# A phase change rearranged: Wz's request, z blocks of block 1, first exponents, masks, constants and loads

## The chip, the cores and the metric

The kernel runs on all eight cores of one Trainium2 chip. Each core works on one of eight new streams of 4096 frames and on four of the 32 short continuations of 64 frames; no core waits for another. The metric is device time in microseconds (us) of the slowest core.

## The reference

One layer, then a final RMSNorm. An input projection feeds two token mixers whose outputs go through one output projection, with a plain residual add:

```python
h = rms_norm(x, norm_in_w) @ w_in
u, v, g, z, xbc, dt_raw = jnp.split(h, SPLITS, axis=-1)
a_out, vn = gmlp_branch(u, v, g, ...)          # u * (W_s LN(v) + b) * silu(g), chunks of 128
b_out, h_last, new_conv = mamba_branch(z, xbc, dt_raw, ...)
y = x + jnp.concatenate([a_out, b_out], axis=-1) @ w_out
```

The mamba branch runs a causal convolution of width 4 and SiLU over xBC, then a state-space scan with 16 heads of 64 in two groups with a state of 128, evaluated in chunks of 64 frames. Within a chunk `y_diag` takes C times B, a decay mask and x; `y_off` takes C and the state carried in. After that come the skip `x * d_skip` and RMSNorm(y * silu(z)). Outputs are y, the scan's and the convolution's final states and the normalised v rows of the continuations.

## The kernel before

The 4352 frames of a core are 34 tiles of 128 (32 of the stream, 2 of continuations) and 9 blocks of four tiles (block 8 has two). Work has two phases, and every engine's program is an order written out by hand, with semaphores between engines.

**Phase 1** (`pool_project`, `act_project`, `dve_project`, `pe_project`, `sp_project`) goes over blocks m and, in each, over eight heads h. TensorE computes a block of Wx, Wg and Wu by xT (L661) into four PSUM banks used in turn, the spatial gate (L702), and the next block's v (L632, L633). ScalarE moves conv inputs out (L791, L799), makes silu(g) (L814) and the convolution's silu (L807) into one of three buffers `actb`, which SP stores to `actd`. VectorE does the convolution's three steps (L973), ug (L1006) and mx (L1013). POOL multiplies both into aT (L1108), which SP stores to `atd`, and has side work: the carried conv columns, xhat, the v rows of the continuations (`ov`, L1116 to L1120), the constants of the decay matmuls (`rows_const(0)` and `rows_const(1)`, L1067 to L1070), and the load of Wz. Wz lies in the space of Wv, so the profile calls it Wv; its request (L1112) waits for the last v step of all (`v_full`, `dt_full`). In block 8 TensorE also makes the eight z blocks of block 0 (`z_first`, L673), two per head from head 2 on, which need Wz.

**Phase 2** (`pool_scan`, `act_scan`, `dve_scan`, `pe_scan`, `sp_scan`) goes over tiles t. TensorE computes the decay matmuls (L1476), whose exponent ScalarE takes (`lexp`, L1636) into Mt; C by B (`cb`, L1465), which VectorE copies out (`cb_mask`, L1721) and multiplies into Mt (`m_half`, L1727); y_diag and y_off (`inner`, L1487, L1497), which VectorE joins (`y_mid`, L1704, L1708); skip and transpose (`turn`, L1510, L1513), to which VectorE multiplies silu(z) (`b_half`, L1716); the chunk's state (`state`, L1523); and the output projection of the tile before (`out_a`, L1554, `out_b`, L1563). Each tile t with 4 <= t < 32 also makes two of the next block's eight z blocks (`z_block`, L1455), which ScalarE turns into silu(z) (`silu_z`, L1630). The eight z blocks of block 1 are made ahead of tile 0. All of TensorE's steps are in one queue: what stands behind a waiting step waits too.

SP issues loads and stores in one queue (q1): `sp_half(f)` brings xBC and its transpose for two tiles (L1186, L1187) into `half[f % 2]`; `sp_rfl(t)` brings decay rows (L1196), `sp_rows(f)` further ones, `sp_aT` the aT of two tiles (L1852), XR the residual (L1867). POOL's own loads (Wz, Wo at L1833, in four requests of 1 MB) are a second queue (q0). `first_phase_over(e)` makes an engine wait until all of phase 1's results have landed, as phase 2 uses their space again; the aT store of block 8's last head is the last of them. The exponent of the chunk decays (cdp, cds, ead, wdec) is signalled by `dec_ready`.

Of the kernel before, what the change touches and what calls it, by code (L numbers as in the profile page):

```python
# [68 lines left out]
def build_nc():  # L69
# [51 lines left out]
    with es:  # L121
# [906 lines left out]
        def pool_project():  # L1028
# [44 lines left out]
            for m in range(NB):  # L1073
                T = ntok(m)
                for h in range(8):
                    if m == 7 and h == 3:
                        rows_const(0)
                    if m == 0 and h in (0, 2):
                        c = 2 + h // 2
                        pool.wait_ge(pe_pro, 7 if c == 2 else 9)  # L1080
                        wload(ld_wg[c], Wg, OG, c)
                        wload(ld_wu[c], Wu, OU, c)
                        wload(ld_wx[c], Wx, OX, c)
# [24 lines left out]
                    aT_ready.inc(nc.gpsimd.tensor_tensor(out=aTr[h % 4][:, 0:T], in0=mx[:, h % 2, 0:T], in1=ug[h % 2][:, 0:T], op=ALU.mult))  # L1108
                    if m == 7 and h == 6:
                        pool.wait_ge(v_full, 34)  # L1110
                        pool.wait_ge(dt_full, 9)
                        ld_wz.inc(nc.gpsimd.dma_start(out=Wz, in_=w3[:, :, OZ:OZ + 1024]))  # L1112
                    if m == 8 and h in (1, 3):
# [6 lines left out]
                        ov_ready.inc(nc.gpsimd.tensor_tensor(out=VS[:, i, :], in0=VS[:, i, :], in1=VS[:, 3, :], op=ALU.add))  # L1120

            rows_const(1)

# [75 lines left out]
        def sp_project():  # L1199
# [54 lines left out]
            for m in range(NB):  # L1254
                for h in range(8):
# [61 lines left out]
                    if len(chs(m, h)) == 2 and 12 * m + chs(m, h)[0] > 0:  # L1317
                        st_c(12 * m + chs(m, h)[0] - 1)
                    if m == 8 and h in (3, 5):
                        i = h // 4  # L1320
                        sp.wait_ge(ov_ready, i + 1)
                        st_ov.inc(nc.sync.dma_start(out=ov_s[i * 128:i * 128 + 128, :], in_=VS[:, i, :]))
            for p in (10, 11):
                st_c(96 + p)
            st_a(8, 7)
            sp_half(1)

# [106 lines left out]
        def h_add(n, g):  # L1434
            return 2 * n + 2 + g

        def pe_scan():
# [64 lines left out]
            def turn(t, g):  # L1502

                f, r = t // 2, t % 2
                tk = slice(128 * r, 128 * r + 128)
                pe.wait_ge(diag_set, 1)
                pe.wait_ge(ydd_ready, 2 * t + g + 1)
                for q in range(4):
                    k = 4 * g + q
                    nc.tensor.matmul(R2[:, q * 128:(q + 1) * 128], lhsT=diagD[:, k, :], rhs=xbc[f % 2][:, k, tk], start=(q == 0), stop=False,  # L1510
                                     skip_group_check=True)
                for q in range(4):
                    ins = nc.tensor.matmul(R2[:, q * 128:(q + 1) * 128], lhsT=yb[g][:, q * 128:(q + 1) * 128], rhs=identB[:], start=False, stop=(q == 3),  # L1513
                                           skip_group_check=True)
                yT_full.inc(ins)
                read_Y[0] = (b_ready, 2 * t + g + 1)
# [60 lines left out]
            cb(0, 0)  # L1577
            for zb in range(4):
                z_block(1, zb, (P, O)[zb // 2], (read_P, read_O)[zb // 2], zb % 2)
            cb(1, 0)  # L1580
            decay(0, 0, 1)
            for zb in range(4):
                z_block(1, 4 + zb, (P, O)[zb // 2], (read_P, read_O)[zb // 2], zb % 2)
            for g in range(1, 4):
                decay(0, g, (g + 1) % 2)
            for t in range(35):
                if t + 1 < 34:
                    decay(t + 1, 0, 1)
                if t < 34:
                    inner(t, 0)  # L1590
                if t + 1 < 34:
                    decay(t + 1, 1, 0)
# [5 lines left out]
                if t < 34:  # L1598
                    turn(t, 0)
                if 4 <= t < 32:  # L1600
                    z_block(t // 4 + 1, 2 * (t % 4), P, read_P, 0)
                    z_block(t // 4 + 1, 2 * (t % 4) + 1, P, read_P, 1)
# [22 lines left out]
        def act_scan():  # L1625
# [12 lines left out]
            def state_copy(t):  # L1638

                for g in range(2):  # L1640
                    act.wait_ge(h_done, 1 if t == 0 else h_add(t - 1, g))
                    if t > 0:
                        act.wait_ge(yo_full, 2 * (t - 1) + g + 1)
                    hTb_ready.inc(nc.scalar.copy(out=hTb[:, g * 512:(g + 1) * 512], in_=hTf[:, g * 512:(g + 1) * 512]))  # L1644
# [23 lines left out]
            for q in range(2):  # L1668
                act.wait_ge(st_h[q], 16 * 13)
            for zb in range(8):  # L1670
                silu_z(1, zb, (R0, MO)[zb // 2 % 2])
            first_phase_over(act)
            for g in range(4):
                lexp(0, g)
            act.wait_ge(warg_ready, 9)
            nc.scalar.activation(out=cdp[:], in_=cdp[:], func=AF.Exp)
            nc.scalar.activation(out=cds[:], in_=cds[:], func=AF.Exp)
            nc.scalar.activation(out=ead[:], in_=ead[:], func=AF.Exp)
            dec_ready.inc(nc.scalar.activation(out=wdec[:], in_=wdec[:], func=AF.Exp))
            state_copy(0)  # L1680
            for t in range(36):
# [3 lines left out]
                if t >= 2:  # L1685
                    final(t - 2)
                if 4 <= t < 32:
                    silu_z(t // 4 + 1, 2 * (t % 4), R0)
                    silu_z(t // 4 + 1, 2 * (t % 4) + 1, R0)
                if 1 <= t < 35:  # L1690
                    rstd2(t - 1)
                if t + 1 < 32:
                    state_copy(t + 1)
                if t == 31:
                    state_turned()

        def dve_scan():
# [61 lines left out]
            first_phase_over(dve)  # L1759
            h_done.inc(nc.vector.memset(hTf[:], 0.0))  # L1760
            for j in range(8):
                ins = nc.vector.tensor_scalar(out=diagD[:, j, :], in0=identF[:], scalar1=dsk_pp[:, j:j + 1], scalar2=None, op0=ALU.mult)
            diag_set.inc(ins)
            cb_mask(0)
            cb_mask(1)
            m_half(0, 0)
            m_half(0, 1)
            for t in range(35):
# [25 lines left out]
        def pool_scan():  # L1794
            def x_decayed(t):
                f, r = t // 2, t % 2
                pool.wait_ge(ld_half[f % 2], 32 * (f // 2 + 1))
                pool.wait_ge(dec_ready, 1)
                pool.wait_ge(st_full, 2 * (t - 1) if t >= 2 else 0)
# [3 lines left out]
            def state_decay(t):  # L1803
                for n, _ in states(t):
                    if n < 32:
                        pool.wait_ge(hTb_ready, 2 * n + 2)
                        H, cd = v3(hTf[:], 64), cdp[:, t, :].unsqueeze(2).to_broadcast([128, 16, 64])
                    else:
                        pool.wait_ge(ld_ss[t - 32], 32)
                        H, cd = SS[n - 32], cdj[:, n - 32, :].unsqueeze(2).to_broadcast([128, 8, 128])  # L1810
                    hdec_ready.inc(nc.gpsimd.tensor_tensor(out=H, in0=H, in1=cd, op=ALU.mult))  # L1811

            def sample_decays():

                pool.wait_ge(dec_ready, 1)
                for a in range(2):
# [37 lines left out]
        def sp_scan():  # L1854
# [14 lines left out]
            sp_aT(0)  # L1869
            sp_xr(0)  # L1870
            for t in range(37):
                if t % 2 == 0 and 2 <= t < 32:
# [83 lines left out]
```

## Time and profile before

| | us |
|---|---|
| median of 3 runs | 1182.89 (1182.06 to 1185.63) |
| the profiled execution | 1195.81 |
| its span, core 7 (the slowest) | 1194.8 |
| spans of the other cores | 1176.8 to 1189.4 |
| TensorE busy | 1095.5 (92%) |
| VectorE busy | 871.0 (73%) |
| ScalarE busy | 687.9 (58%) |
| POOL busy | 461.4 (39%) |
| chain that ended last, by engine | TensorE 72%, ScalarE 8%, DMA 7%, VectorE 6%, issue 6% |

Stamps in the rows below are microseconds from the start of the span of core 7, where no other core is named. Lines (L661) are those of the kernel before. The chain that ended last goes back from the last instruction to whatever released each step, so time that stands on it is time of the kernel.

### The profile page before, as it was taken

To read this page: it belongs to the slowest core of one execution; us is meant where nothing else is said; L and a number is where in the kernel's file an instruction comes from. 1 tells how busy PE (TensorE), PEld (TensorE's weight loads), DVE (VectorE), ACT (ScalarE), POOL (GpSimd) and SP (SyncE) were. 2 spreads that over 40 slices of the span, in tenths; PEclk is the share of its full clock that TensorE was granted. 3 is DMA by queue.
4 is the path that set the end of the run, shared out by engine and by line. 5 is a ranking of instruction groups with operands and counts; after the bars stand their busy time and mean duration, and the time that the engine had idled before them with its cause. 6 is when DMAs were issued, how large, how long until landed. Compare 5 with 4: busy or idle time off the path is not lost.

```text
span 1194.8 us, 22833 instructions; the slowest of 8 cores (1176.8 to 1194.8 us)
## 1 busy us (share of the span) xinstructions
PE 1095.5 (92%) x6792; PEld 562.8 (47%) x6792; DVE 871.0 (73%) x1354; ACT 687.9 (58%) x1201; POOL 461.4 (39%) x352
## 2 busy tenths in 40 slices
PE   4957989999999999999995968999999999999986
PEld 3423444444444444444443624555555555555553
DVE  3464688887878888887876638767787777678884
ACT  5345474646355564646462544677777777776743
POOL 4302242423314242423533244444444554454562
PEclk9978899999999999999997988999999999999999
DMA  7999545454745564452657386666565867665643
GB/s 225 188 176 174 162 103 163 112 163 114 169 142 131 158 151 149 79 165 62 148 131 149 106 256 185 182 169 165 164 185 153 212 177 205 166 177 160 204 141 125
DMA packets 214341, 189.44 MB, mean 159 GB/s; under 512 B 87209, under 2 KB 188637, under 8 KB 212014
## 3 DMA queue, kind: packets, MB, share of 16 engines
q1 hardware_dynamic: 197214, 171.21, 51.7%
q0 software_dynamic: 17008, 16.78, 9.9%
q8 instruction: 58, 0.95, 0.3%
q14 instruction: 61, 0.50, 0.2%
HBM read 114.26 MB, written 70.41 MB: 155 GB/s over the span
## 4 chain that ended last, share of the span: by engine, by line
PE 72%; ACT 8%; DMA 7%; DVE 6%; issue 6%; SPq 1%; POOL 1%; ACTq 0%; DVEq 0%; POOLq 0%
PE R L661 22%; PE MO L1563 10%; PE MO L1554 9%; PE R L1455 7%; PE R L632 5%; PE R L633 4%; DMA xT<-hd 3%; PE R L1476 2%; DMA Wv<-w_in 2%; DVE acc L973 2%; PE R L673 1%; PE R L1487 1%; PE R L1497 1%; PE R L1510 1%; PE R L1523 1%
## 5 line engine op out<-in xcount | busy, mean ns | idle before, releaser
L973 DVE SCALAR_TENSOR_TENSOR acc<-raw,cst,acc 128x512 f32<-128x512 bf16 (+1 forms) x324 | 288.3, 891 | 82.8 <-ACT raw L799 39.5
L1108 POOL TENSOR_TENSOR aTr<-mx,ug 128x512 bf16<-128x512 f32 (+1 forms) x72 | 91.7, 1273 | 338.2 <-DVE mx L1013 338.2
L661 PE MATMUL R<-xT,Wx 128*128 128x512 bf16 (+1 forms) x864 | 197.2, 374 | 7.8 <-ACT raw L799 5.3
L791 ACT ACTIVATE acc<-R,cst 128x512 f32<-128x512 f32 (+1 forms) x108 | 81.5, 754 | 125.8 <-PE R L661 124.7
L661 PE MATMUL R<-xT,Wg 128*128 128x512 bf16 (+1 forms) x576 | 134.9, 379 | 2.9 <-DVE VagA L900 1.7
L661 PE MATMUL R<-xT,Wu 128*128 128x512 bf16 (+1 forms) x576 | 131.7, 372 | 0.0
L1554 PE MATMUL MO<-Wo,aT 128*128 128x512 bf16 x544 | 130.1, 383 | 0.7 <-DVE XR L1740 0.7
L1563 PE MATMUL MO<-Wo,bT 128*128 128x512 bf16 x544 | 126.8, 379 | 0.0
L661 PEld LDWEIGHTS R<-xT,Wx 128*128 128x128 bf16 x864 | 80.6, 99 | 88.0 <-issue 16.5
L1847 POOL TENSOR_TENSOR XR<-XR,nf_bc 128x1024 f32<-128x1024 f32 x34 | 80.2, 2360 | 106.7 <-ACT XR L1660 106.7
L1811 POOL TENSOR_TENSOR hTf<-hTf,cdp 128x1024 f32<-128x1024 f32 x32 | 60.9, 1902 | 146.0 <-ACT hTb L1644 146.0
L632 PE MATMUL R<-Wv,xT 128*128 128x512 bf16 x272 | 103.4, 380 | 5.5 <-DMA xT<-hd 5.1
L1636 ACT ACTIVATE Mt<-R 128x512 bf16<-128x512 f32 x136 | 77.1, 596 | 54.1 <-PE R L1476 50.8
L633 PE MATMUL R<-Wv,xT 128*128 128x512 bf16 x272 | 103.7, 381 | 0.0
L1455 PE MATMUL R<-xT,Wv 128*128 128x512 bf16 (+1 forms) x480 | 101.7, 365 | 0.0
L1704 DVE TENSOR_TENSOR ye<-R,ead 128x512 f32<-128x512 f32 x68 | 46.9, 690 | 74.3 <-PE R L1497 74.3
L772 ACT COPY VS<-R 128x1024 f32<-128x1024 f32 x34 | 34.3, 1015 | 94.4 <-PE R L633 94.4
L661 PEld LDWEIGHTS R<-xT,Wg 128*128 128x128 bf16 x576 | 56.7, 101 | 65.9 <-issue 12.3
L661 PEld LDWEIGHTS R<-xT,Wu 128*128 128x128 bf16 x576 | 57.0, 99 | 63.1 <-issue 6.2
L1554 PEld LDWEIGHTS MO<-Wo,aT 128*128 128x128 bf16 x544 | 53.3, 99 | 62.1 <-issue 4.1
L1727 DVE TENSOR_TENSOR Mt<-Mt,CBm 128x1024 bf16<-128x1024 bf16 x68 | 68.3, 1004 | 11.4 <-ACT Mt L1636 11.4
L1563 PEld LDWEIGHTS MO<-Wo,bT 128*128 128x128 bf16 x544 | 50.3, 98 | 48.6
(251 smaller groups left out, 1944.0 us busy)
## 6 DMA issues: line engine op xcount, KB each, us to landing
XF<-xp SPq DMA_DIRECT2D x32, 512.0 KB, 5.7
XR<-xp SPq DMA_DIRECT2D x32, 512.0 KB, 4.8
yp<-XR SPq DMA_DIRECT2D x32, 512.0 KB, 5.0
actd<-actb SPq DMA_DIRECT2D x96, 128.0 KB, 2.2
aT<-atd SPq DMA_DIRECT2D x17, 512.0 KB, 5.5
xtd<-xT SPq DMA_DIRECT2D x8, 1024.0 KB, 7.1
atd<-aTr SPq DMA_DIRECT2D x64, 128.0 KB, 4.3
xT<-xtd SPq DMA_DIRECT2D x8, 1024.0 KB, 6.4
```

The costliest lines, as they stand in the source:

```text
L632: nc.tensor.matmul(P[:, 0:512], lhsT=lh, rhs=Wv[:, kk, 0:512], start=(kk == 0), stop=(kk == 7))
L633: ins = nc.tensor.matmul(P[:, 512:1024], lhsT=lh, rhs=Wv[:, kk, 512:1024], start=(kk == 0), stop=(kk == 7))
L661: ins = nc.tensor.matmul(P[:, 0:T], lhsT=W[:, kk, c * 128:(c + 1) * 128], rhs=X[:, kk, 0:T], start=(kk == 0), stop=(kk == 7))
L791: nc.scalar.activation(out=acc[:, p % 3, 0:T], in_=P, func=AF.Identity, scale=cwb[:, p, 3:4], bias=cwb[:, p, 4:5])
L973: ins = nc.vector.scalar_tensor_tensor(out=A, in0=src, scalar=cwb[:, p, k:k + 1], in1=A, op0=ALU.mult, op1=ALU.add)
L1108: aT_ready.inc(nc.gpsimd.tensor_tensor(out=aTr[h % 4][:, 0:T], in0=mx[:, h % 2, 0:T], in1=ug[h % 2][:, 0:T], op=ALU.mult))
L1455: ins = nc.tensor.matmul(B[b][:, 0:T], lhsT=Wz[:, k, zb * 128:(zb + 1) * 128], rhs=xT[xb][:, k, 0:T], start=(k == 0), stop=(k == 7))
L1554: ins = nc.tensor.matmul(O[c], lhsT=aT[f % 2][:, k, 128 * r:128 * r + 128], rhs=Wo[:, k, c * 512:(c + 1) * 512], start=(k == 0), stop=(k = ...
L1563: ins = nc.tensor.matmul(O[c], lhsT=bT[t % 2][:, k, :], rhs=Wo[:, 8 + k, c * 512:(c + 1) * 512], start=(k == 0), stop=(k == 7))
L1636: L_ready.inc(nc.scalar.activation(out=Mt[t % 2][:, 512 * g:512 * g + 512], in_=R1[:, b * 512:b * 512 + 512], func=AF.Exp))
L1727: M_ready.inc(nc.vector.tensor_tensor(out=M3, in0=M3, in1=CBm[t % 2][:, g:g + 1, :].to_broadcast([128, 8, 128]), op=ALU.mult))
L1847: fin_ready.inc(nc.gpsimd.tensor_tensor(out=XR[(t - 2) % 3][:], in0=XR[(t - 2) % 3][:], in1=nf_bc[:], op=ALU.mult))
```

## The change

- POOL's request for Wz moves from behind aT of head 6 of block 7 to behind aT of head 3.
- The second store of v rows is issued at head 4 instead of 5 of block 8; `rows_const(1)` runs before head 6 of block 8 instead of after phase 1.
- `sp_half(1)` moves from the end of phase 1 to behind `first_phase_over`, aT(0) and XR(0).
- Of block 1's z blocks, 0 to 3 stay ahead of tile 0, with the decay matmuls of tile 0 between them; 4 to 7 move to tiles 2 and 3. Silu of blocks 2 and 3 is taken at the end of tile 0. `cb(1, 0)` moves into tile 0.
- ScalarE takes ead and wdec between the exponents of tile 0, cds and cdp last; `dec_ready` is now counted in three steps.
- VectorE masks CB of tile 0 first, zeroes hTb itself, makes diagD in two halves and masks tile 1's CB after M. The zeroing of hTf is POOL's, in place of tile 0's product, and ScalarE's first copy of the state is gone.

```diff
@@
+                    if m == 8 and h == 6:
+                        rows_const(1)
@@
-                    if m == 7 and h == 6:
+                    if m == 7 and h == 3:
                         pool.wait_ge(v_full, 34)
                         pool.wait_ge(dt_full, 9)
                         ld_wz.inc(nc.gpsimd.dma_start(out=Wz, in_=w3[:, :, OZ:OZ + 1024]))
@@
-            rows_const(1)
@@
-                    if m == 8 and h in (3, 5):
-                        i = h // 4
+                    if m == 8 and h in (3, 4):
+                        i = h - 3
                         sp.wait_ge(ov_ready, i + 1)
@@
             st_a(8, 7)
-            sp_half(1)
@@
         def h_add(n, g):
-            return 2 * n + 2 + g
+            return 2 * n + 1 + g
@@
-                pe.wait_ge(diag_set, 1)
+                pe.wait_ge(diag_set, g + 1)
@@
             cb(0, 0)
-            for zb in range(4):
-                z_block(1, zb, (P, O)[zb // 2], (read_P, read_O)[zb // 2], zb % 2)
-            cb(1, 0)
             decay(0, 0, 1)
-            for zb in range(4):
-                z_block(1, 4 + zb, (P, O)[zb // 2], (read_P, read_O)[zb // 2], zb % 2)
-            for g in range(1, 4):
-                decay(0, g, (g + 1) % 2)
+            for zb in range(2):
+                z_block(1, zb, P, read_P, zb)
+            decay(0, 1, 0)
+            for zb in range(2):
+                z_block(1, 2 + zb, O, read_O, zb)
+            decay(0, 2, 1)
+            decay(0, 3, 0)
@@
                     inner(t, 0)
+                if t == 0:
+                    cb(1, 0)
@@
-                if 4 <= t < 32:
+                if 2 <= t < 32:
                     z_block(t // 4 + 1, 2 * (t % 4), P, read_P, 0)
@@
-            for zb in range(8):
-                silu_z(1, zb, (R0, MO)[zb // 2 % 2])
+            for zb in range(2):
+                silu_z(1, zb, R0)
             first_phase_over(act)
-            for g in range(4):
-                lexp(0, g)
+            lexp(0, 0)
+            lexp(0, 1)
             act.wait_ge(warg_ready, 9)
-            nc.scalar.activation(out=cdp[:], in_=cdp[:], func=AF.Exp)
+            dec_ready.inc(nc.scalar.activation(out=ead[:], in_=ead[:], func=AF.Exp))
+            dec_ready.inc(nc.scalar.activation(out=wdec[:], in_=wdec[:], func=AF.Exp))
+            lexp(0, 2)
+            lexp(0, 3)
             nc.scalar.activation(out=cds[:], in_=cds[:], func=AF.Exp)
-            nc.scalar.activation(out=ead[:], in_=ead[:], func=AF.Exp)
-            dec_ready.inc(nc.scalar.activation(out=wdec[:], in_=wdec[:], func=AF.Exp))
-            state_copy(0)
+            dec_ready.inc(nc.scalar.activation(out=cdp[:], in_=cdp[:], func=AF.Exp))
@@
                     state_copy(t + 1)
+                if t == 0:
+                    silu_z(1, 2, MO)
+                    silu_z(1, 3, MO)
@@
             first_phase_over(dve)
-            h_done.inc(nc.vector.memset(hTf[:], 0.0))
-            for j in range(8):
-                ins = nc.vector.tensor_scalar(out=diagD[:, j, :], in0=identF[:], scalar1=dsk_pp[:, j:j + 1], scalar2=None, op0=ALU.mult)
-            diag_set.inc(ins)
             cb_mask(0)
+            for g in range(2):
+                hTb_ready.inc(nc.vector.memset(hTb[:, g * 512:(g + 1) * 512], 0.0))
+            for g in range(2):
+                for j in range(4 * g, 4 * g + 4):
+                    ins = nc.vector.tensor_scalar(out=diagD[:, j, :], in0=identF[:], scalar1=dsk_pp[:, j:j + 1], scalar2=None, op0=ALU.mult)
+                diag_set.inc(ins)
+                m_half(0, g)
             cb_mask(1)
-            m_half(0, 0)
-            m_half(0, 1)
@@
-                pool.wait_ge(dec_ready, 1)
+                pool.wait_ge(dec_ready, 2)
                 pool.wait_ge(st_full, 2 * (t - 1) if t >= 2 else 0)
@@
                         pool.wait_ge(hTb_ready, 2 * n + 2)
+                        pool.wait_ge(dec_ready, 3)
@@
-                    hdec_ready.inc(nc.gpsimd.tensor_tensor(out=H, in0=H, in1=cd, op=ALU.mult))
+                    if n == 0:
+                        hdec_ready.inc(nc.gpsimd.memset(hTf[:], 0.0))
+                    else:
+                        hdec_ready.inc(nc.gpsimd.tensor_tensor(out=H, in0=H, in1=cd, op=ALU.mult))
@@
             sp_aT(0)
             sp_xr(0)
+            sp_half(1)
             for t in range(37):
```

## Rows read from the trace of the kernel before

**Rows 1.** Timeline, TensorE: start, us, engine, line, operation, tiles, [idle before].

```profile
651.74 6.08 PE L673 MATMUL R<-xT,Wv 128*128 128x512 bf16 x16 [11.80 <-DMA Wv<-w_in]
...
659.20 1.05 PE L661 MATMUL R<-xT,Wg 128*128 128x256 bf16 x8
...
661.07 3.62 PE L673 MATMUL R<-xT,Wv 128*128 128x512 bf16 x16
```

**Rows 2.** Timeline of TensorE on core 2, where it waits for Wz.

```profile
633.44 6.09 PE L673 MATMUL R<-xT,Wv 128*128 128x512 bf16 x16 [8.87 <-DMA Wv<-w_in]
```

**Rows 3.** Chain that ended last, in time: start, us, what.

```profile
687.35 2.52 DMA atd<-aTr
...
734.06 0.21 PE R L1476
...
745.82 0.22 PE R L1476
```

**Rows 4.** Timeline, TensorE: turn of tile 0, then the start of tile 1.

```profile
712.23 0.58 PE L1510 MATMUL R<-XF,diagD 128*128 128x128 bf16 x4
...
718.11 0.42 PE L1465 MATMUL R<-VS 128*128 128x128 bf16 x2
...
719.80 0.59 PE L1487 MATMUL R<-XF,Mt 128*128 128x64 bf16 x8 [0.85 <-DVE bT L1716]
```

**Rows 5.** Stretches: us, busy PE, PEld, DVE, ACT, POOL, clock, DMA share, GB/s.

```profile
710.00:712.00 2.00, 1.74 (x4) 0.24 (x3) 1.30 (x3) 1.76 (x4) 2.00 (x2) 0.50 1.10 347
...
768.00:782.00 14.00, 14.00 (x100) 7.44 (x98) 10.24 (x18) 10.20 (x17) 6.66 (x3) 1.00 0.53 166
```

**Rows 6.** POOL's timeline at head 3 of block 7; the chain at the Wz load.

```profile
602.39 1.16 POOL L1108 TENSOR_TENSOR aTr<-mx,ug 128x512 bf16<-128x512 f32 x1 [4.03 <-DVE mx L1013]
...
627.17 24.18 DMA Wv<-w_in
```

**Rows 7.** Timeline, VectorE: conv beside row constants, conv alone, ug of block 8.

```profile
591.70 3.90 DVE L973 SCALAR_TENSOR_TENSOR acc<-raw,cst,acc 128x512 f32<-128x512 bf16 x3 [1.69 <-ACT raw L799]
...
597.48 2.46 DVE L973 SCALAR_TENSOR_TENSOR acc<-raw,cst,acc 128x512 f32<-128x512 bf16 x3
...
645.02 0.42 DVE L1006 TENSOR_TENSOR ug<-R,sg 128x256 bf16<-128x256 f32 x1
```

**Rows 8.** Queues (packets, MB, share), 642:644, then 710:712; act stores' landing.

```profile
q0 software_dynamic: 116, 0.24, 93.6%
...
q1 hardware_dynamic: 116, 0.11, 20.1%
...
q0 software_dynamic: 149, 0.61, 94.8%
...
q1 hardware_dynamic: 149, 0.09, 15.4%
...
DMA to landing us min/median/max: 5.2/14.9/17.3
```

**Rows 9.** SP's timeline: an earlier half's transpose, an act store.

```profile
593.21 6.47 SPq L1187 DMA_TRANSPOSE XF<-actd  x1
...
604.68 0.34 SPq L1236 DMA_DIRECT2D actd<-actb  x1
```

**Rows 10.** Timeline, POOL: aT of head 6, block 8.

```profile
683.49 0.67 POOL L1108 TENSOR_TENSOR aTr<-mx,ug 128x256 bf16<-128x256 f32 x1 [6.39 <-DVE mx L1013]
```

**Rows 11.** Issue to landing: aT(0), XR(0), the two parts of Rfl(2).

```profile
DMA to landing us min/median/max: 19.3/19.3/19.3
...
DMA to landing us min/median/max: 20.7/20.7/20.7
...
DMA to landing us min/median/max: 8.1/9.0/9.8
```

**Rows 12.** Timeline, ScalarE: the act copies of head 5 and head 6, block 7.

```profile
616.26 0.65 ACT L807 ACTIVATE actb<-acc 128x512 bf16<-128x512 f32 x1
...
619.00 0.62 ACT L807 ACTIVATE actb<-acc 128x512 bf16<-128x512 f32 x1
```

More of the change, by code:

```diff
@@ L1640, in state_copy @@
                 for g in range(2):
-                    act.wait_ge(h_done, 1 if t == 0 else h_add(t - 1, g))
-                    if t > 0:
-                        act.wait_ge(yo_full, 2 * (t - 1) + g + 1)
+                    act.wait_ge(h_done, h_add(t - 1, g))
+                    act.wait_ge(yo_full, 2 * (t - 1) + g + 1)
                     hTb_ready.inc(nc.scalar.copy(out=hTb[:, g * 512:(g + 1) * 512], in_=hTf[:, g * 512:(g + 1) * 512]))
@@ L1686, in act_scan @@
                     final(t - 2)
-                if 4 <= t < 32:
+                if 2 <= t < 32:
                     silu_z(t // 4 + 1, 2 * (t % 4), R0)
@@ L1810, in state_decay @@
                         H, cd = SS[n - 32], cdj[:, n - 32, :].unsqueeze(2).to_broadcast([128, 8, 128])
-                    hdec_ready.inc(nc.gpsimd.tensor_tensor(out=H, in0=H, in1=cd, op=ALU.mult))
+                    if n == 0:
+                        hdec_ready.inc(nc.gpsimd.memset(hTf[:], 0.0))
+                    else:
+                        hdec_ready.inc(nc.gpsimd.tensor_tensor(out=H, in0=H, in1=cd, op=ALU.mult))
             def sample_decays():
-                pool.wait_ge(dec_ready, 1)
+                pool.wait_ge(dec_ready, 3)
                 for a in range(2):
```

## The prediction, made before the changed kernel was run

> **What bounds the kernel now.** I read four views. The page first: TensorE is busy 92% of the span and carries 72% of the chain that ended last, so time can only come from places where it stands still or runs slow. The table of stretches puts these places between 628 and 734 us, where the first phase ends and the scan begins; from there the tiles are regular. The TensorE timeline of that stretch names the waits, and the DMA view tells what the queues did. The execution read here spans 1194.8 us (1195.81 with what lies around it); the median of the runs is 1182.89. All stamps below are on the clock of this old trace, so that a shift can be read off.
>
> The reader is to see three things. First, at 639.9 TensorE reaches the first gate block of z and stands 11.80 us for Wz, whose load left POOL at 627.17, and its first 16 matmuls then take 6.08 us where the next 16 take 3.62 [rows 1]. The other cores stand there too, the shortest time on core 2 with 8.87 [rows 2]. Second, after the last store of aT has landed (687.35 + 2.52) [rows 3], twenty-two microseconds pass until TensorE turns the first tile's output (712.23), with the granted clock at 0.50 of full speed (1.2 of 2.4 GHz) around 711 [rows 4, 5], after TensorE had mostly stood idle since 702. Third, a tile without z blocks takes 11.76 us (734.06 to 745.82) [rows 3] and one with two takes 14.00, in which TensorE is busy 14.00 [rows 5]. Two z blocks are about 3.5 us of it (16 matmuls like the 3.62 of rows 1, which overlap their neighbours a little), so 1.2 us of each z-free tile is idle TensorE.
>
> **The change part by part.**
>
> *Wz three heads sooner.* Its request waits for v_full and dt_full, whose last matmul ran at 593.1, and stands behind aT of block 7, head 3, which ends at 603.55 [rows 6]. The load takes 24.18 us with the queues full [rows 6]; now it is issued at 603.6 and is there by 628 at the latest, 12 us before its use. What is late next: VectorE. ug of block 8, head 2, ends at 645.44 [rows 7], held up by conv steps that run slow beside POOL's work on the v rows, and head 3's Wg block needs that bank. It started at 659.20 [rows 1]; so the gain is 659.20 - 645.45 = 13.7 us on this core. Other cores stood up to 2.9 us less, so I take 12.8 for the slowest core of an ordinary run. From there to the end of block 8 the order of the work is the old one and TensorE has no wait of note, so the 12.8 stays.
>
> *What the early load collides with.* While POOL's load runs, both queues get through the same number of packets, 116 each in 2 us, however small SP's are [rows 8]. In block 7 SP's queue holds at about 606.2 (2.6 us after the issue, as with the old load) the two layer-norm rows, 1 MB or 256 packets of 4 KB, then 128 packets each for an aT store, the act store issued at 604.68 [rows 9] and another aT store. At 45 packets per us for these large ones (an estimate, below the 58 of rows 8 in the ratio of the bytes in a pair) and 58 for small ones the act store is through at 606.2 + 5.7 + 4.4, landed at 617.2. ScalarE's L807 of 616.26 [rows 12] needs its buffer: a wait of 1.0. The next store (609.09) is 256 packets further, landed at 621.4, where L807 of 619.00 waits 1.4 more. ScalarE is followed closely there by TensorE, so I charge 2.4 us. Bounds: 0 (POOL's packets slower than that), and 6, if each store takes the 14.9 us that the stores of block 8 took beside the old load [rows 8].
>
> *Second row constants before head 6 of block 8.* POOL's four steps (some 5.4 us) fit in its idle 6.39 us before aT of head 6 [rows 10]. The v-row store that they wait for goes out a head sooner and needs 2.7 us. But VectorE's conv beside the same four steps in block 7 took 3.90 against 2.46 [rows 7]: at half the width I charge 0.5 of the 0.7 (0 to 1.5).
>
> *Scan start.* Removed before the first CB mask: the memset of hTf and diagD on VectorE, some 4 us; cds and cdp leave the way of ead and wdec on ScalarE; four z blocks (6.9 us) leave TensorE. With F = 689.9 for the last landing: mask 690.6; Silu of two blocks ends 690.6, issue and table load 2.0, two exponents 1.2, ead and wdec 1.1: 694.9; exponents of groups 2 and 3 to 696.1; M half 0.7, mask of tile 1 0.4, the two y steps 1.6: 698.8. The turn of tile 0 could start at 699, 13.2 us sooner, and tile 1 at 704.9 (the old distance is 718.11 - 712.23 [rows 3, 4]). The new hTb memsets lie in ScalarE's table load. POOL's memset of hTf takes the place of a product of 1.9 us. Silu of z blocks 2 and 3, with two table loads of 1.28, ends by 708.6.
>
> *Half 1 moved behind aT(0) and XR(0).* This decides what of the 13 us is kept. CB of tile 2 stands at the end of tile 0 in TensorE's queue and needs half 1, and tile 1's first decay needs Rfl(2), which SP issues after half 1. The old order had half 1 issued ahead of F, and it all landed by 696 in a quiet queue. In the new one it is behind 1024 packets of aT(0), beside POOL's Wo load, which now starts at F. In the old trace aT(0), issued at 695.19, needed 19.3 us and XR(0) 20.7, and the queues moved 149 packets each per 2 us at 347 GB/s [rows 8, 11]. In the new order Wo 4.2 MB, aT(0) and XR(0) 1.05 MB and half 1 1.43 MB must all move from about 692.5 on: at 300 GB/s 22.2 us, hence half 1 at 714.7, Rfl(2) at about 716.0. Tile 1 starts at 716.0 rather than 718.1, and its first wait of 0.85 for bT [rows 4] is gone: -3.0 (bounds: -13 with no queueing, +9 below). The clock falls as before, and I let it come back as far into the tile as before.
>
> By a page of the Trainium skill (DMA: Bandwidth & Descriptors, "Queues, rings and completion order") each engine takes turns between queues packet by packet, not byte by byte. The equal counts of 149 agree. Were the turns by bytes, SP's 2.5 MB would have half the rate and half 1 would be there at 692.5 + 17 = 709.5, 5 us sooner.
>
> *z blocks in tiles 2 and 3.* Each becomes a tile of 14.00 for one of 11.76: +4.5. The four blocks' old place is already counted in the scan start.
>
> **Sum**: -12.8 + 2.4 + 0.5 - 3.0 + 4.5 = -8.4; on the core of the trace -13.7 instead, -9.3 in all, 1186.5 for 1195.8. From the median: 1182.9 - 8.4 = 1174.5.
>
> **The rivals.**
> A. Half 1 does not hold tile 1: it moves beside Wo, or its share is larger. Against: the 19.3 us of aT(0). For: in a quiet queue half 1 was through in about 7 us. Then tile 1 starts at 705 to 710: 6 to 10 us more, 1164.5 to 1168.5.
> B. Block 7 pays the full 14.9 us per store: 1178.
> C. Slower: SP is held in half 1's issue until aT(0) and XR(0) are through. Then 708.5 + 1.4 + 6.5 us for the transpose's issue (6.47 in block 7 [rows 9]) + 1.1 and 9.8 for Rfl(2) [rows 11]: 727.3 and not 716.0, 11.3 more, and with 1.3 more at the lower clock 1187. It decides against the change once Rfl(2) lands after 728. For: a transpose's issue is long already, so something in it may well wait for room. Against: it was no longer than 6.47 us here, though stores were in the queue.
> D. The request is sooner but the load ends late all the same, as its issue waits in POOL's order: 1183. Against: aT of head 3 ended at 603.55.
>
> **How the numbers follow.** Forecast 0.56, A 0.22, B 0.12, C 0.06, D 0.04. The range runs from A with a cheap block 7 (1163) to B with half 1 three us later (1181); the cases outside are C, D and the far end of A. About 0.3% is what this kernel's measurement can tell: below 1179.3 lie the forecast, A and most of B, 0.87; C gives slower, 0.05; the rest is no change, 0.08.
>
> **What would show it.** Right: no wait for Wz in block 8; L807 waiting for act stores in block 7 for one to three us; VectorE's M half and y steps of tile 0 some 13 us nearer to the last landing; then a wait of about 10 us at CB of tile 2 or at the first decay, ended by a DMA; tiles 2 and 3 at 14.0 us. A tile 1 that starts within 16 us of the last landing would prove A. Wrong: new TensorE waits of over 5 us in block 7, or Rfl(2) landing over 30 us after F.

## Result and the profile after

The changed kernel takes **1180.62 us** against 1185.69 us for the kernel before, each the median of 20 runs; the mean ratio is 0.9966 with an interval of 0.9956 to 0.9976. By the ratio that is 4.0 us less time (0.34%, interval 2.8 to 5.2; the medians differ by 5.1), where 8.4 were forecast. The direction is right, and the gain is a little under half of the forecast. The ratio leaves out the few runs of either kernel in which the cores of one die ran at a lower clock and some per cent longer.

The profiled execution took 1178.32 us. It spans 1177.3 us on core 2, where that of before spanned 1194.8 on core 7 and was itself 10 us over its kernel's median, so the two spans must not be subtracted. On the page of after (head line, tenths of the clock in 40 slices, chain):

```profile
span 1177.3 us, 22840 instructions; the slowest of 8 cores (1166.7 to 1177.3 us)
...
PEclk9978999999999999999998969999999999999998
...
PE 73%; ACT 7%; DVE 6%; issue 5%; DMA 3%; SPq 3%; POOL 1%; DVEq 0%; ACTq 0%; POOLq 0%
```

In the chain DMA fell from 7% to 3%, and SP's issues rose from 1% to 3%, which is the story in small: TensorE no longer waits for the load of Wz, and an issue on SP's queue has come onto the path. The one low digit of the clock in the middle, the 6, is the start of the scan.

**Wz.** TensorE's timeline where it used to stand [rows 1, 2], core 2 of after:

```profile
636.19 1.04 PE L661 MATMUL R<-xT,Wx 128*128 128x256 bf16 x8
637.16 0.65 PE L746 MATMUL R<-identF,AG 128*64 128x128 f32 x4
638.88 1.03 PE L661 MATMUL R<-xT,Wg 128*128 128x256 bf16 x8 [1.07 <-DVE ug L1006]
639.75 1.04 PE L661 MATMUL R<-xT,Wu 128*128 128x256 bf16 x8
```

The 8.87 us of this core [rows 2] are gone. Head 3's Wg block waits 1.07 us for VectorE's ug, the successor that the forecast named.

**Start of the scan.** The main steps and waits of TensorE from the last gate block into tile 1, core 2 of after (L1464 is CB, L1475 decay, L1509 the turn, L1553 the output's first half):

```profile
667.05 0.27 PE L1464 MATMUL R<-XF 128*128 128x128 bf16 x2 [1.04 <-DVE ug L1006]
...
672.85 0.38 PE L1475 MATMUL R<-XF 128*128 128x512 bf16 x1 [1.48 <-DVE CBm L1725]
...
680.95 0.38 PE L1509 MATMUL R<-XF,diagD 128*128 128x128 bf16 x4
...
685.90 0.58 PE L1509 MATMUL R<-XF,diagD 128*128 128x128 bf16 x4 [0.95 <-DVE yb L1712]
...
695.97 0.37 PE L1464 MATMUL R<-VS 128*128 128x128 bf16 x2 [9.06 <-DMA VS<-actd]
697.33 0.58 PE L1475 MATMUL R<-XF,VS 128*128 128x512 bf16 x1 [0.98 <-DMA XF<-rd]
...
698.99 3.62 PE L1553 MATMUL MO<-Wo,aT 128*128 128x512 bf16 x8
```

The last store of aT lands at 672.12 (chain below). The first turn follows 8.8 us later (680.95), where it took 22.4 before (712.23 against 689.87) [rows 3, 4]. Then TensorE stands 9.06 us for half 1 (VS<-actd) and 0.98 for Rfl(2) (XF<-rd). So 13.5 us are won, and most of them are lost again at the next wait. The chain of after in order of time names it:

```profile
668.20 3.92 DMA atd<-aTr
672.19 0.61 SPq L1861
672.80 0.06 issue
672.86 0.64 SPq L1876
673.54 1.22 SPq L1186
674.76 0.04 issue
674.80 18.73 SPq L1187
693.54 0.05 issue
693.65 0.51 SPq L1196
694.16 0.05 issue
694.20 2.88 DMA XF<-rd
```

SP is held for 18.73 us in one instruction, the issue of half 1's transposing load; in block 7 an earlier half's took 6.47 [rows 9], and the same load of half 1 before (SP, core 7) took 4.88:

```profile
689.15 4.88 SPq L1187 DMA_TRANSPOSE VS<-actd  x1
```

Rfl(2) is issued only when SP is free again. What the DMA engines of core 2 of after did meanwhile (queues at 674:678, at 682:686 and at 692.5:696, then the landing of Wo's four requests):

```profile
q1 hardware_dynamic: 1164, 1.03, 79.6%
...
q0 software_dynamic: 342, 1.32, 85.3%
q1 hardware_dynamic: 345, 0.18, 16.6%
...
q1 hardware_dynamic: 2327, 0.71, 103.4%
...
DMA to landing us min/median/max: 9.8/13.7/17.3
```

First aT(0) and XR(0) go through nearly alone (landed 5.3 and 6.4 us after their issue, and not 19.3 and 20.7 as in [rows 11]), since Wo, which POOL asks for from 672.88 on, had moved only 21 packets by 678. From then on half 1's small packets alternate one for one with Wo's large ones: 345 against 342, 0.18 MB against 1.32. The last part of Wo lands at 692.5 (asked for at 675.2, 17.3 us before); only then does SP's queue go fast, 2327 packets in 3.5 us. From 672 to 696 SP's queue moved 5382 packets and POOL's 1088, so with equal counts all of Wo goes through ahead of most of half 1. All eight cores of after show it: the transposing issue ends 0.9 to 1.5 us behind Wo's last landing, and half 1 lands 3.1 to 3.9 us behind it. What tile 0 waits for is thus the end of the Wo load. This is read off the traces; no run took Wo away.

The clock is low during the wait; two stretches of core 2 (columns as in [rows 5]):

```profile
686.00:690.00 4.00, 0.91 (x8) 0.64 (x7) 2.15 (x4) 2.88 (x4) 1.54 (x1) 0.50 1.03 364
...
716.00:730.00 14.00, 14.00 (x100) 7.42 (x99) 10.26 (x18) 10.18 (x18) 5.74 (x3) 1.00 0.42 134
```

The second is as long as tile 2, which now has two z blocks: 14.00 us, all of it TensorE, like the tile with z of [rows 5].

**The same on all cores.** The start of a tile or block is read off TensorE's timeline of each core; the table gives the differences, as a mean of the eight cores of each profile, in us. "Block 8" runs from its first to its last spatial-gate matmul (L702), "tile 0" from CB of tile 0 to CB of tile 2, which stands at its end, "tiles 1, 2" from there to CB of tile 4, "rest of tiles" to the last CB, and "tail" from there to the end of TensorE's work. The kernels below after are those of the experiments; "fastest version" is the last of them.

| kernel | block 7 | block 8 | tile 0 | tiles 1, 2 | rest of tiles | tail |
|---|---|---|---|---|---|---|
| before | 58.4 | 51.9 | 32.0 | 25.3 | 402.0 | 39.4 |
| Wz alone | 58.2 | 40.6 | 31.8 | 25.5 | 402.0 | 39.4 |
| after | 58.2 | 42.0 | 29.2 | 27.5 | 404.3 | 39.9 |
| after, half 1 early | 58.2 | 41.8 | 20.3 | 35.1 | 404.3 | 40.1 |
| after, Wz late | 57.9 | 52.2 | 28.6 | 28.2 | 404.3 | 40.1 |
| after, z in front | 58.0 | 41.7 | 29.5 | 24.6 | 402.5 | 40.2 |
| fastest version | 58.1 | 40.6 | 25.1 | 27.8 | 402.6 | 39.5 |

The mean hides one thing. In after, tile 0 lasts from 26.9 us (cores 3 and 4) to 32.7 (core 5), where it lasts 31.8 to 32.2 on every core before. Core 5 of after:

```profile
680.98 0.59 PE L1509 MATMUL R<-XF,diagD 128*128 128x128 bf16 x4 [0.96 <-DVE yb L1712]
694.57 0.37 PE L1464 MATMUL R<-VS 128*128 128x128 bf16 x2 [12.58 <-DMA VS<-actd]
```

Its transposing load landed 27.0 us after the issue, where the other seven took 20.6 to 25.4. The spread is that of the Wo load: from POOL's first request to the last landing it took 18.5 us on core 3 (tile 0: 26.9) and 24.7 on core 5 (tile 0: 32.7), with the others in nearly the same order between them. The slowest core of this execution as a whole was core 2, with 28.9 us for tile 0, so a slow start is not all that makes a core the slowest.

### The profile page after: what moved, and what is told of

It reads as the page before. It is cut to its first block, busy times and chain, and to the rows that moved or that the text cites. A ratio compares the mean times of both kernels' runs of the same rounds, so it can differ in the third digit from the quotient of the medians.

```text
span 1177.3 us, 22840 instructions; the slowest of 8 cores (1166.7 to 1177.3 us)
## 1 busy us (share of the span) xinstructions
PE 1089.3 (93%) x6792; PEld 562.4 (48%) x6792; DVE 905.0 (77%) x1355; ACT 691.8 (59%) x1205; POOL 448.9 (38%) x352
## 4 chain that ended last, share of the span: by engine, by line
PE 73%; ACT 7%; DVE 6%; issue 5%; DMA 3%; SPq 3%; POOL 1%; DVEq 0%; ACTq 0%; POOLq 0%
PE R L661 24%; PE MO L1562 10%; PE MO L1553 10%; PE R L1454 8%; PE R L632 5%; PE R L633 4%; DVE acc L973 3%; PE R L1475 2%; DMA XF<-xp 2%; SPq L1187 2%; PE R L1486 1%; PE R L1496 1%; PE R L1522 1%; PE R L1509 1%; PE R L1512 1%
## 5 line engine op out<-in xcount | busy, mean ns | idle before, releaser
L1553 PE MATMUL MO<-Wo,aT 128*128 128x512 bf16 x544 | 130.1, 383 | 0.7 <-DVE XR L1744 0.7
L1454 PE MATMUL R<-xT,Wv 128*128 128x512 bf16 (+1 forms) x496 | 105.3, 365 | 0.0
L1731 DVE TENSOR_TENSOR Mt<-Mt,CBm 128x1024 bf16<-128x1024 bf16 x68 | 103.5, 1523 | 0.8 <-ACT Mt L1637 0.7
L1708 DVE TENSOR_TENSOR ye<-R,ead 128x512 f32<-128x512 f32 x68 | 46.9, 689 | 57.9 <-PE R L1496 57.9
L1553 PEld LDWEIGHTS MO<-Wo,aT 128*128 128x128 bf16 x544 | 53.2, 98 | 62.2 <-issue 4.1
```

The costliest lines, as they stand in the source:

```text
L1454: ins = nc.tensor.matmul(B[b][:, 0:T], lhsT=Wz[:, k, zb * 128:(zb + 1) * 128], rhs=xT[xb][:, k, 0:T], start=(k == 0), stop=(k == 7))
L1553: ins = nc.tensor.matmul(O[c], lhsT=aT[f % 2][:, k, 128 * r:128 * r + 128], rhs=Wo[:, k, c * 512:(c + 1) * 512], start=(k == 0), stop=(k = ...
L1731: M_ready.inc(nc.vector.tensor_tensor(out=M3, in0=M3, in1=CBm[t % 2][:, g:g + 1, :].to_broadcast([128, 8, 128]), op=ALU.mult))
```

## The experiments

Each ratio is against the kernel before on the same chip, with its interval; a microsecond is worth 0.00084.

**Is it the kernel, and what is Wz worth alone?** The kernel before once more, then with nothing but the earlier request:

```diff
-                    if m == 7 and h == 6:
+                    if m == 7 and h == 3:
```

> The kernel before, unchanged, profiled a second time. My theory: the execution that I had read was a dear one, 10 us over the median of 20 runs (1195.8 against 1185.7), and it showed the wait for Wz too long. Then TensorE waits for Wz 5 to 9 us on the slowest core instead of 11.8, and block 8 takes 46 to 50 us from its first to its last gate matmul instead of 54.0. The rival: the wait is 9 to 12 us in every execution, and what the change gains there is lost elsewhere; then it is 9 us or more again. Time as before, ratio 1.000 within 0.002.

Measured 0.9987 (0.9964 to 1.0011), no difference. Block 8 took 51.9 us by the mean over cores, as before, and TensorE stood 8.1 to 10.8 us for Wz. The trace that I had read was long, but not in this wait, so the theory fell and its rival stands.

> The kernel before with one part of the change: Wz asked for behind head 3 of block 7 instead of head 6. My prediction's terms: -12.8 in block 8 and +2.4 in block 7, so -10.4 us (ratio 0.991). My theory now: block 7 costs nothing (its length was the same in the changed kernel), and the wait is worth 6 to 9 us, ratio 0.992 to 0.995. The rival, that the slowest core is set by something in the first phase that the wait only hides: under 4 us, ratio above 0.997.

Measured **0.9908** (0.9873 to 0.9942), 1175.97 us: 10.9 us by the ratio, 9.9 by the mean over cores, 11.3 in block 8. The term of the prediction (0.991) holds and the smaller one of my theory does not. This one part of the change is faster than the whole change. Core 3 reaches head 3 like this:

```profile
634.16 3.62 PE L673 MATMUL R<-xT,Wv 128*128 128x512 bf16 x16
637.62 1.04 PE L661 MATMUL R<-xT,Wx 128*128 128x256 bf16 x8
638.58 0.65 PE L746 MATMUL R<-identF,AG 128*64 128x128 f32 x4
639.45 1.03 PE L661 MATMUL R<-xT,Wg 128*128 128x256 bf16 x8 [0.22 <-DVE ug L1006]
```

The rest of the change must therefore cost 6.9 us by the ratios (0.9966 less 0.9908, the latter with 4 us of interval either way) or 4.1 by the mean over cores (-5.8 against -9.9), where I had it at +2.0. The other way round, everything but Wz (the request back at head 6 in the changed kernel):

> The changed kernel with Wz asked for behind head 6 of block 7 again. It isolates the request beside all the other parts. If the request is worth 6 to 9 us (my theory), this is 2 to 5 us slower than the kernel before, ratio 1.002 to 1.004, as the scan start with tiles 2 and 3 costs about 1.5 to 2 us by the two traces. By my prediction's terms it would be 10.4 us over the changed kernel, ratio 1.005. The rival that the request is worth under 4 us gives at most 0.9995.

Measured 1.0023 (0.9999 to 1.0048), 1188.81 us: 2.7 us slower than before on either count. Core 2 stands 11.05 us for Wz again. Inside the changed kernel the request is thus worth 6.7 us by the ratios and 8.5 by the mean over cores, alone 10.9 and 9.9. It is the gain of this change whichever way it is tested, and the rest is a loss of 2.7 to 6.9 us.

**Is it half 1's place?** In the changed kernel the call goes back ahead of aT(0):

```diff
             st_a(8, 7)
+            sp_half(1)
...
             sp_xr(0)
-            sp_half(1)
```

> The changed kernel with the loads of half 1 issued at the end of the first phase again, ahead of aT(0) and XR(0). In the changed kernel the CB matmul of tile 2 waits 9.06 us for them and the first decay matmul 0.98 more. If that wait holds the start of the scan, it goes, tile 1 starts 8 to 10 us sooner and the ratio to the kernel before falls from 0.9966 to about 0.989. The rival: aT(0), XR(0) and Wo then land later and out_a of tile 0, or ScalarE with its extra table loads, takes the place of the wait; then 2 to 5 us are gained, ratio 0.992 to 0.995.

Measured 0.994 (0.9917 to 0.9963), 1178.79 us: 3 us better than after, not the 13 that the start gained, and in the range of the rival. Core 3, SP and then TensorE:

```profile
665.43 9.03 SPq L1187 DMA_TRANSPOSE VS<-actd  x1
675.62 0.63 SPq L1862 DMA_DIRECT2D aT<-atd  x1
676.31 0.62 SPq L1877 DMA_DIRECT2D XR<-xp  x1
677.04 4.38 SPq L1196 DMA_DIRECT2D XF<-rd  x2
```

```profile
683.41 0.37 PE L1465 MATMUL R<-VS 128*128 128x128 bf16 x2 [0.95 <-DMA VS<-actd]
695.47 0.59 PE L1476 MATMUL R<-XF,VS 128*128 128x512 bf16 x1 [11.69 <-DMA XF<-rd]
```

The transpose's issue is down to 9.03 us (4.7 to 9.0 over the cores) and the wait for half 1 to 0.95, and now Rfl(2), behind aT(0) and XR(0) in the same queue, lands last: tile 0 fell by 8.9 us in the table and tiles 1 and 2 rose by 7.6. What stands last in SP's queue beside the Wo load pays for it. Half 1's place was a part of the loss, and not the cause of it.

**The row constants.** `rows_const(1)` back behind the loops of the first phase:

> The changed kernel with the second row constants after the first phase again, and nothing else. In the changed kernel the last head of block 8 takes 3.9 us on every core where it took 2.7, as a conv of VectorE takes 3.44 us for 1.66 beside POOL's four steps. If those steps cost 1.2 us there, this gains 1.0 to 1.5 us on the changed kernel (ratio to the kernel before 0.9953 to 0.9958) less what a later Wo load gives back. The rival, my prediction's term of 0.5 for it, gives 0.9962. If the Wo load, now 3 us later, holds the output projection, it is slower than the changed kernel.

Measured 0.9982 (0.996 to 1.0004). By the mean over cores it is 4.7 us faster than before and after is 5.8, so nothing is won and the expected 0.9955 is missed. Block 8 came out 0.7 us shorter (41.3), but tile 0 took 31.4 us instead of 29.2: the wait for half 1 has grown, to 14.08 us on core 2 (9.06 in after). What the constants cost is seen in VectorE's conv of the last heads, core 2 of after:

```profile
656.88 1.89 DVE L973 SCALAR_TENSOR_TENSOR acc<-raw,cst,acc 128x256 f32<-128x256 bf16 x3
660.49 3.44 DVE L973 SCALAR_TENSOR_TENSOR acc<-raw,cst,acc 128x256 f32<-128x256 bf16 x3 [1.73 <-ACT raw L797]
```

Three conv steps take 3.44 us beside POOL's row constants and 1.89 just before (0.63 each). And the last head lasts 3.9 us on every core of after, and 2.7 on every core before: 1.2 us, where I charged 0.5. By the Trainium skill (GPSIMD Engine Reference, "Specifications") GpSimd shares its SBUF interfaces with VectorE, and an instruction of VectorE with two SBUF inputs contends for them. The conv step is one (raw and acc), and the trace agrees: 3.44 for 1.89.

**The Wo load.** After with half 1 early, and the second half of Wo requested after the decayed x of tile 1:

```diff
-            for c in range(4):
+            for c in range(2):
...
+                if t == 0:
+                    for c in (2, 3):
+                        ld_wo[c // 2].inc(nc.gpsimd.dma_start(out=Wo[:, 4 * c:4 * c + 4, :], ...))
```

> The kernel half1_back with the second half of Wo asked for only after POOL's x_decayed of tile 1. In half1_back the first decay matmul of tile 1 waits 4.8 to 11.7 us for Rfl(2), which stands in SP's queue behind 1024 packets of aT(0) that take turns with Wo's packets. If Wo's 1024 packets set that, halving what is asked for at once ends this wait 6 to 8 us sooner, and the ratio falls from 0.994 to 0.987 to 0.990. The rival: the bytes set it and not the order, or Wo's second half comes too late for out_b: ratio 0.993 to 0.996.

Measured 0.9966 (0.9953 to 0.998). The mean over cores gained 8.9 us, the slowest core of each run 4.3 on average: core 0 stands 8.51 us for Rfl(2), core 4 not at all. Splitting the load removes the wait on some cores, and the time does not follow; it came out behind both expectations. From the mean core to the slowest it is 9.8 us here and 5.2 before.

**The z blocks.** z 4 to 7 go into tiles 0 and 1, each pair at the place that it had in tiles 2 and 3:

> The changed kernel with the four moved z blocks of block 1 in tiles 0 and 1 instead of 2 and 3. TensorE stands 9 us in tile 0 for half 1, so two blocks cost nothing there, and tiles 2 and 3 fall from 14.0 us to 11.8. If the z blocks cost what the tiles show, 4.5 us come back, less up to 3.4 in tile 1: 1 to 4.5 us gained, ratio 0.9928 to 0.9958. The rival: Silu of four blocks ahead of the state copy delays the state and tile 0 grows by what tiles 2 and 3 lose; then ratio 0.996 to 0.998.

Measured 0.9973 (0.9957 to 0.9988): no gain. The wait for half 1 shrinks (3.28 us on core 0 and 4.26 on core 4, from 8.28 and 5.21), and the rest of the tiles lasts 0.7 us longer (405.0), where it should have been shorter: on core 0 tiles 2 and 3, now without z, take 12.5 and 13.3 us and not 11.8, with waits of 1.7 and 1.6 us for VectorE's bT. All of these together, with Rfl(2) issued ahead of XR(0):

> Wz early, half 1 at the end of the first phase, row constants after it, z blocks in tiles 0 and 1, Wo in two halves, Rfl(2) ahead of XR(0). By the segments: 11 us of block 8 as in wz_only, tile 0 and 1 at 12 + 10 + 15 us instead of 8 + 23 + 14, tiles 2 and 3 at 11.8: 18 us less than the kernel before, ratio 0.985. If the loads still hold tile 1, 0.988 to 0.991, no better than wz_only with 0.9908.

Measured 0.995 (0.9932 to 0.9968): 7.72 us of waiting for Rfl(2) on core 0, and slower than either expectation. Then the four blocks in front of tile 0, as in the kernel before but right behind the decay matmuls. Their silu follows the first exponents on ScalarE; all else is as in the change:

```diff
             decay(0, 3, 0)
+            for zb in range(4, 8):
+                z_block(1, zb, (P, O)[zb // 2 % 2], (read_P, read_O)[zb // 2 % 2], zb % 2)
...
-                if 2 <= t < 32:
+                if 4 <= t < 32:
```

> The changed kernel with the four moved z blocks ahead of tile 0 again, behind the four decay matmuls, and nothing else. My theory: the 6.9 us of TensorE work lie in the 9 us that tile 0 stands for half 1, so the wait shrinks to 2 or 3 us, and tiles 2 and 3 fall to 11.8 us each: 4.5 us gained on the changed kernel, ratio 0.9928. The rival: Silu of six blocks behind the first exponents holds tile 0, and the wait is replaced by it; then ratio 0.996.

Measured **0.9899** (0.9873 to 0.9925), 1174.53 us: 7.9 us better than the change by the ratios (four runs, interval 3 us either way) and 5.2 by the mean over cores; I had expected 4.5. SP is held as long as in the change and TensorE's wait is only shorter, as core 4 shows (SP, then TensorE):

```profile
661.97 19.78 SPq L1187 DMA_TRANSPOSE VS<-actd  x1
```

```profile
657.43 3.61 PE L1454 MATMUL R<-xT,Wv 128*128 128x512 bf16 x16
...
661.09 3.62 PE L1454 MATMUL MO<-xT,Wv 128*128 128x512 bf16 x16
...
665.22 3.61 PE L1454 MATMUL R<-xT,Wv 128*128 128x512 bf16 x16
669.63 3.61 PE L1454 MATMUL MO<-xT,Wv 128*128 128x512 bf16 x16 [0.80 <-ACT HN L1633]
...
685.59 0.37 PE L1464 MATMUL R<-VS 128*128 128x128 bf16 x2 [3.30 <-DMA VS<-actd]
```

In the table tile 0 lasts 29.5 us with two more pairs of z blocks in it, 29.2 without: in this place they cost nothing, as TensorE would stand idle for half 1 anyway. (The transposing issue again ends 0.9 to 1.1 us behind Wo's last landing, on all eight cores.) In tiles 2 and 3 they cost 2.9 + 1.8 us. As a check the move by itself, on the kernel with Wz alone:

> The kernel wz_only with z blocks 4 to 7 in tiles 2 and 3 and the rest of the scan start as before. By my prediction's term tiles 2 and 3 cost 4.5 us more, and the 6.9 us of TensorE ahead of tile 0 go only as far as the loads allow: Rfl(2) is issued behind decay of tile 0, which comes up to 6.9 us sooner. If half 1 and Rfl(2) set the start, nothing comes back and the ratio is 0.9945; if TensorE and ScalarE set it, 6.9 us come back and it is 0.989.

Measured 0.995 (0.993 to 0.9969) against 0.9908 for Wz alone: 5.0 us worse, close to the 0.9945 of the case in which the loads set the start. The table's columns for it are 23.7, 32.5 and 404.4: what leaves tile 0 comes back as a wait for Rfl(2) (7.13 us on core 4) and as longer tiles.

**Half 1 early with z in front, and an order of SP's queue.**

> The same with half 1 issued at the end of the first phase. Half1_back had tile 1 waiting 5 to 12 us for Rfl(2) instead. If the loads end at the same time whatever their order, the z blocks fill that wait too and this equals z_front within 2 us, ratio 0.991 to 0.993. If the order matters, Rfl(2) lands some 5 us sooner than half 1 did and the ratio is 0.987 to 0.990.

Measured 0.9909 (0.9886 to 0.9931), the same as z in front alone, as expected if the loads end together whatever their order. The last kernel adds the late row constants, and SP issues aT(0), Rfl(2), XR(0):

```diff
             sp_half(1)
...
             sp_aT(0)
+            sp_rfl(2)
             sp_xr(0)
```

> Wz early, row constants after the first phase, half 1 at its end, all z blocks ahead of tile 0 behind the decay matmuls, SP's order aT(0), Rfl(2), XR(0). Block 8 41 us, the first exponents and M of tile 0 made while TensorE does z, tile 0 some 6 us shorter than in wz_only, tiles 2 and 3 at 11.8. If Rfl(2) lands by 22 us after the last landing, nothing waits: 5 to 7 us under wz_only, ratio 0.985 to 0.987. If the loads hold tile 1 as in every version so far, it equals wz_only, 0.990 to 0.992.

Measured **0.9882** (0.9858 to 0.9906), **1172.03 us**, 14.0 us under the kernel before by the ratio and so 10.0 better than the change. Core 4, SP and TensorE:

```profile
660.99 4.83 SPq L1187 DMA_TRANSPOSE VS<-actd  x1
666.99 0.63 SPq L1863 DMA_DIRECT2D aT<-atd  x1
667.72 1.36 SPq L1196 DMA_DIRECT2D XF<-rd  x2
669.13 0.48 SPq L1878 DMA_DIRECT2D XR<-xp  x1
```

```profile
686.01 0.58 PE L1476 MATMUL R<-XF,VS 128*128 128x512 bf16 x1 [2.83 <-DMA XF<-rd]
```

The issue is back at 4.83 us (Wo is asked for at 666.5, behind its end) and the wait is 2.83. So something still waits, and the gain is between the two that I had expected. It beats both kernels, though its interval overlaps those of z in front and of Wz alone, so its lead over these is not settled.

## Why the prediction was half right

**Wz three heads sooner (-12.8, and +2.4 in block 7): right as a sum, each term too large.** Alone it brought 10.9 us by the ratio and 9.9 by the mean over cores, against -10.4 for the two terms. Block 8 gave 11.3, and block 7 took 0.3 at most: its shortest is 57.7 us before and 58.0 with Wz alone and after, its mean no longer (58.4, 58.2, 58.2). The wait that I charged appears once, on core 2 of after:

```profile
610.64 0.63 ACT L807 ACTIVATE actb<-acc 128x512 bf16<-128x512 f32 x1 [1.09 <-DMA actd<-actb]
```

1.09 us where 1.0 was worked out, but on one core of eight (with Wz alone on three, 0.5 to 1.3), and the 1.4 behind it is missing. The forecast's 45 packets per us are not what [rows 8] give in the ratio of the bytes in a pair: 58 at 3.0 KB is some 29 at 6.1. The agreement in the 1.0 is then partly luck. Rival B (14.9 us a store) falls: the act stores issued on core 2 between 594 and 612 us landed within 10.7 us. So does D, since no core waits for Wz.

**Row constants (+0.5): +1.2**, for the reason given, with the slow conv at 3.44 for 1.89 us at this width. The 0.5 had halved the loss of the 512-wide steps [rows 7].

**Scan start (-13.2 before the transfers): right.** The first turn came 8.8 us after the last landing (forecast 9.1).

**Half 1 behind aT(0) and XR(0) (-3.0): right for the mean core, its make-up not, and taken for all cores.** On core 2 half 1 was there 23.6 us after the last landing (24.8 forecast) and Rfl(2) 25.0 (26.1), and tile 0 is 2.8 us shorter by the mean over cores. But aT(0) and XR(0), which I had moving beside Wo for some 19 us, landed 5.3 and 6.4 us after their issue. The rest went to half 1, 1.4 MB in small packets turn by turn with Wo. That the time came out is in part luck: I had divided all the bytes by one rate, and half 1 and Wo do end within 4 us of each other. Of rival C the hold came true, 18.5 to 24.6 us on all eight cores, but not its reason: aT(0) and XR(0) had landed by 679.3 on core 2 and SP was held until 693.5. Its price was wrong too, since Rfl(2) needs 2.9 us and not 9.8 once it is issued, with Wo through.

By the Trainium skill (DMA: Bandwidth & Descriptors, "Queues, rings and completion order") each DMA engine serves its queues in turn, one packet each. The trace agrees: 345 packets beside 342 in 4 us.

**z blocks in tiles 2 and 3 (+4.5): right for the tiles, wrong for their old place.** The tiles cost 4.5 us as said, 14.00 each. I counted the 6.9 us that left the start as part of the 13.2, and so they were, but by then the transfers were the bound and the 6.9 us bought idle time. With z in front, tile 0 is the same (29.5 for 29.2). I should have asked what TensorE does while it waits for half 1.

**Tail (nothing): +0.5.** Not foreseen: the last part lasts 40.8 or 40.9 us instead of 39.4 on three of eight cores of after (1, 6 and 7), as the granted clock drops once more there. Core 1:

```profile
1142.00:1144.00 2.00, 2.00 (x11) 0.89 (x10) 0.79 (x2) 0.00 (x0) 0.00 (x0) 0.50 0.32 125
```

Over the three profiles of after, half 1 early and Wz late it is 11 of 24 cores; over the two of before and that of Wz alone it is none of 24. The kernel with Wz early and nothing but the z blocks moved has it on 4 cores of 8, z in front on 5 and the fastest version on 1, so it does not hang on one part of the change. Its cause stays open.

**The sum, and the step that failed.** -9.9 (Wz alone) + 1.2 - 2.8 + 4.5 + 0.5 = -6.5 for the mean core, where -5.8 was measured; with the 8.5 that the request is worth inside the change it is -5.1. So for the mean core the forecast of -8.4 was 2.6 us too good, above all because the row constants took 1.2 for 0.5 and the tail 0.5 for nothing, and because Wz brought less.

The other 1.8 us lie between the mean core and the time, which is the slowest core's: -4.0. Here the forecast failed in a step of its own: it worked out the -3.0 of the scan start on the core of the trace and took it as the gain of the time, with no term for a spread between cores. Before, tile 0 lasts 31.8 to 32.2 us on every core, and one core could stand for all. In after it lasts 26.9 to 32.7, a gain of 5.1 us on one core and a loss of 0.8 on another. Over the runs the distance from the mean core to the slowest went from 5.3 to 6.7 us. These two numbers alone are not well apart (each is known to 0.4), but the kernel with Wo in two parts, whose tiles 1 and 2 last 27.8 to 39.2 us by core, has 9.8. How much of the added distance is tile 0 and how much the tail was not separated.

Rival A (half 1 does not hold tile 1) fell with the 9.06 us.

## What to carry to other kernels

When work is moved off a stretch, look at what ends that stretch once the work is gone: if it is a transfer, the place of the moved work was free, and its new place is not. Do not price a change of order in a queue by the one core that was read: ask how far the cores will differ. Where two queues take turns packet by packet, a load in many small packets can be held until one in few large packets is through. Test the parts singly: here one part of the change, alone, beat the change.

## What was not expected of the hardware

- The issue of a transposing load held its queue as long as another queue's load ran beside it: 18.5 to 24.6 us, ending 0.9 to 1.5 us behind the last landing of Wo (eight cores of after). It took 4.7 to 9.0 with the load of half 1 ahead of Wo and 4.8 to 6.5 in the fastest version, where Wo is asked for some 5 us behind it. Ordinary issues of the same queue took 0.3 to 1.3 us there. It is no firm rule: in the kernel with the row constants late, where Wo is asked for 0.1 to 2.4 us behind the transposing issue and not 1.1 to 1.9 ahead of it, the issue ended 2 to 30 us before Wo's last landing, and on two cores half 1 landed some 11 us before it.
- The same load of half 1 landed between 20.6 and 27.0 us after its issue, by core, in one execution; Wo's load beside it took 18.5 to 24.7.
- The granted clock fell to 0.50 (1.2 GHz) in the tail on some cores only (core 1 near 1142 us), after TensorE had stood 1.49 us and run short 64-row matmuls; other cores had the same stop (core 0, 1.49 us) and kept 2.4 GHz in the tail.
